# Final norm and output stores of the last stage: three column chunks and four-row operations

**Profile.** How to read it: one execution, slowest core, us unless ns; L and a number is a source line. 1 busy time by engine, 2 the same in 40 slices (tenths; PEclk the granted TensorE clock), 3 DMA queues, 4 the chain that set the end, 5 groups by cost and what they waited for, 6 DMA issues and landing times.

```text
span 2482.7 us, 44548 instructions; the slowest of 8 cores (2465.1 to 2482.7 us)
## 1 busy us (share of the span) xinstructions
PE 2280.9 (92%) x15857; PEld 1466.7 (59%) x15857; DVE 1367.0 (55%) x2725; ACT 890.7 (36%) x1632; POOL 674.0 (27%) x753
## 2 busy tenths in 40 slices
PE   4898999879998899877999999999999999999994
PEld 3477887548446565445667545555555676446773
DVE  3668434874335735884421496888888985000113
ACT  3665543652226534553121343333333332111110
POOL 0336522550003723541100130222221210110223
PEclk8999998999999999998999999999999999999997
DMA  8785788934986865846668999766655896997997
GB/s 195 151 168 107 129 160 130 121 101 136 192 157 134 193 140 98 127 120 205 153 123 173 173 193 178 165 154 158 162 145 132 184 177 123 178 152 130 174 202 153
DMA packets 83336, 381.52 MB, mean 154 GB/s; under 512 B 9904, under 2 KB 18352, under 8 KB 58032
## 3 DMA queue, kind: packets, MB, share of 16 engines
q0 software_dynamic: 43952, 283.27, 62.7%
q1 hardware_dynamic: 34560, 78.63, 11.2%
q10 hardware_dynamic: 4608, 16.78, 1.8%
HBM read 576.88 MB, written 59.85 MB: 256 GB/s over the span
## 4 chain that ended last, share of the span: by engine, by line
PE 71%; DVE 10%; issue 7%; ACT 5%; DMA 3%; POOL 1%; SPq 0%; DVEq 0%; POOLq 0%; ACTq 0%
PE psum L978 23%; PE psum L1001 12%; PE psum L922 10%; PE psum L491 7%; PE psum L860 5%; PE psum L623 5%; PE psum L683 2%; ACT L1112 1%; DMA t_xst<-xl 1%; DMA t_wslot<-w_down 1%; DVE t_caccb L1665 1%; DMA x_B<-t_mo 1%; DVE t_cacc L1673 1%; DVE t_mix L1895 1%; PE psum L1021 1%
## 5 line engine op out<-in xcount | busy, mean ns | idle before, releaser
L978 PE MATMUL psum<-t_h,t_wslot 128*128 128x324 bf16 (+2 forms) x4224 | 697.5, 326 | 3.6 <-DVE t_fa L2119 2.9
L978 PEld LDWEIGHTS psum<-t_h,t_wslot 128*128 128x128 bf16 x4224 | 410.3, 97 | 290.2 <-issue 7.0
L1001 PE MATMUL psum<-t_actT,t_wslot 128*128 128x321 bf16 (+1 forms) x1936 | 323.8, 329 | 5.8 <-DMA t_wslot<-w_down 4.1
L1506 ACT ACTIVATE t_fa<-psum,t_cpk 128x510 f32<-128x510 f32 (+2 forms) x264 | 175.9, 671 | 422.7 <-PE psum L978 313.0
L1001 PEld LDWEIGHTS psum<-t_actT,t_wslot 128*128 128x128 bf16 x1936 | 188.6, 98 | 141.4 <-issue 9.8
L922 PE MATMUL psum<-t_mix,t_wslot 128*128 128x321 bf16 (+1 forms) x1536 | 255.8, 329 | 5.0 <-ACT t_accw L1455 3.1
L922 PEld LDWEIGHTS psum<-t_mix,t_wslot 128*128 128x128 bf16 x1536 | 150.8, 98 | 108.5 <-issue 5.5
L2175 DVE TENSOR_TENSOR t_accf<-t_accf,t_sqf 128x510 f32<-128x510 f32 (+2 forms) x32 | 23.3, 730 | 322.4 <-ACT t_sqf L1534 322.4
L2108 DVE SCALAR_TENSOR_TENSOR t_fa<-psum,t_cpk,t_fa 128x510 f32<-128x510 f32 (+2 forms) x264 | 150.3, 569 | 76.9 <-ACT t_fa L1506 76.1
L2295 POOL TENSOR_TENSOR t_cacc<-t_cacc,t_caccb 128x512 f32<-128x512 f32 (+2 forms) x88 | 117.1, 1332 | 214.6 <-DVE t_caccb L1665 140.9
L2119 DVE SCALAR_TENSOR_TENSOR t_fa<-psum,t_cpk,t_fa 128x510 f32<-128x510 f32 (+2 forms) x264 | 150.4, 570 | 18.7 <-DVE t_fa L2108 0.5
(11 more groups left out here) (316 smaller groups left out, 3622.1 us busy)
## 6 DMA issues: line engine op xcount, KB each, us to landing
t_wslot<-w_up POOLq DMA_DIRECT2D x62, 1024.0 KB, 11.0
t_wslot<-w_in POOLq DMA_DIRECT2D x60, 1024.0 KB, 9.8
t_wslot<-w_down POOLq DMA_DIRECT2D x64, 704.0 KB, 8.9
t_wslot<-w_out POOLq DMA_DIRECT2D x32, 1024.0 KB, 11.2
t_wslot<-w_v POOLq DMA_DIRECT2D x16, 1024.0 KB, 9.9
t_wslot<-w_ub POOLq DMA_DIRECT2D x16, 1024.0 KB, 6.3
t_sj<-sstT POOLq DMA_DIRECT2D x32, 512.0 KB, 10.9
o_sst_s<-t_sj ACTq DMA_DIRECT2D x32, 512.0 KB, 6.7
```

The source lines that it names most:

```text
L978: o = pe.matmul(bk[:, 0:n], W[:, kk * 128:(kk + 1) * 128], h[:, k, c0:c0 + n], start=(k == 0), stop=(k == 15))
L1001: o = pe.matmul(bk[ck][:, 0:n], W[:, k * 128:(k + 1) * 128], actT[g][:, kk, c0:c0 + n], start=(kk == 0), stop=(kk == 43))
L1506: a.activation(fa[q][z][:, o0:o0 + w], pb("fconv", g, c, z, ck)[:, 2:2 + w], AF.Identity, bias=fcw[:, ch, 3:4], scale=fcw[:, ch, 2:3]).the ...
```

**Starting point.**

| | us |
|---|---|
| median of 3 runs | 2484.11 (2481.86 to 2485.22) |
| the profiled execution: its own time | 2484.28 |
| its span, slowest core (core 1) | 2482.7 |
| PE busy | 2280.9 (92%) |
| DVE busy | 1367.0 (55%) |
| ACT busy | 890.7 (36%) |
| POOL busy | 674.0 (27%) |
| chain that ended last: PE, DVE, issue, ACT, DMA | 71%, 10%, 7%, 5%, 3% |

**Computes.**

```python
x = x + rms_norm(mix, p["norm_mix_post"])
f, new_ffn_conv = conv_ffn(rms_norm(x, p["norm_ffn_pre"]), ...)   # f = (gelu(g) * u) @ w_down
x = x + rms_norm(f, p["norm_ffn_post"])
# rms_norm(f, w) = f * rsqrt(mean(f*f, features) + EPS) * w
```

**Patch.** The columns of rows 14 and 15 and of the whole final norm of group B are cut into chunks of 321, 161 and 160. ScalarE applies the weight of the norm while it evacuates a bank. VectorE multiplies four rows in one instruction, with the reciprocal root repeated over the rows. The sums take four rows each: GpSimd rows 0 to 7, VectorE rows 8 to 15. There are 12 stores, each of four rows and one chunk. The banks of the mean are used in turn, so the third mean waits for the products of the first chunk.

```diff
+LCH = [(0, 321), (321, 161), (482, 160)]
+    x1p = place(0, "x1p", [128, 12, 656])
+    x1q = place(32.5, "x1q", [128, 3, 656])
 # pe_down, group B
-            for ck, (c0, n) in enumerate(DCH[g]):
+            for ck, (c0, n) in enumerate(LCH):
...
-                    if (f, ck) == (14, 1):
-                        pe_final_mean(pe, 0)
+                    if f == 14 and ck:
+                        pe_final_mean(pe, ck - 1)
 # pe_final_mean
+        if ck == 2:
+            pe.wait_ge(dq.h, dq.of("yn", "B", 3, 0))
 # act_down
-            a.copy(fo[g][:, f, c0:c0 + n], bk)
+            if g == "A":
+                a.copy(fo[g][:, f, c0:c0 + n], bk)
+            else:
+                a.activation(fo[g][:, f, c0:c0 + n], bk, AF.Identity, scale=nfo[:, f:f + 1])
...
-            evac(14, 1)
-            act_final_rs(a, 0)
-            evac(15, 1)
-            act_final_rs(a, 1)
+            for ck in (1, 2):
+                evac(14, ck)
+                act_final_rs(a, ck - 1)
+                evac(15, ck)
+            act_final_rs(a, 2)
 # dve_down
-            v.scalar_tensor_tensor(y, y, nfo[:, f:f + 1], ps[:, CB + ck, 0:n], MUL, MUL)
+            y = fo[g][:, 4 * r:4 * r + 4, c0:c0 + n]
+            v.tensor_tensor(y, y, mk(ps[:, CB + ck % 2, 0:n], [(0, 4), (1, n)]), MUL)
+        part(14, 0)
+        part(15, 0)
+        part(14, 1)
+        yn(0, 0)
+        yn(1, 0)
+        part(15, 1)
+        yn(2, 0)
+        yn(3, 0)
+        part(14, 2)
+        y(2, 0)
+        y(3, 0)
+        yn(0, 1)
+        yn(1, 1)
+        part(15, 2)
+        yn(2, 1)
+        yn(3, 1)
+        y(2, 1)
+        y(3, 1)
+        yn(0, 2)
+        yn(1, 2)
+        for r in (2, 3):
+            yn(r, 2)
+            y(r, 2)
+    def final_add(e, r, ck):
+        c0, n = LCH[ck]
+        y = fo["B"][:, 4 * r:4 * r + 4, c0:c0 + n]
+        if r < 3:
+            return e.tensor_tensor(y, y, x1p[:, 4 * r:4 * r + 4, c0:c0 + n], ADD)
+        e.tensor_tensor(y[:, 0:3, :], y[:, 0:3, :], x1q[:, :, c0:c0 + n], ADD)
+        return e.tensor_tensor(y[:, 3, :], y[:, 3, :], FI["B"]["x1"][15][:, c0:c0 + n], ADD)
 # pool_final
+        for ck in range(3):
+            for r in range(2):
+                pl.wait_ge(dq.h, dq.of("yn", "B", r, ck))
+                final_add(pl, r, ck).then_inc(po.h, po.ev("y", "B", r, ck))
 # sync_prog
-        for ck, (c0, n) in enumerate(DCH["B"]):
-            for f in range(16):
-                ...
-                s.dma_start(out=yT["B"][f, :, c0:c0 + n], in_=fo["B"][:, f, c0:c0 + n])
+        for r, ck in ((0, 0), (2, 0), (1, 0), (3, 0), (2, 1), (3, 1), (0, 1), (1, 1), (2, 2), (0, 2), (3, 2), (1, 2)):
+            ...
+            s.dma_start(out=yT["B"][4 * r:4 * r + 4, :, c0:c0 + n].rearrange("f p c -> p f c"),
+                        in_=fo["B"][:, 4 * r:4 * r + 4, c0:c0 + n])
```

More of the change, by code:

```diff
@@ L307, in emit @@
                 "rs": place(158.4375, "rsf", [128, 642]),
-                "x1": [place(at + 2.5625 * i, "x1r", [128, 642]) for at, n in ((0, 12), (32.5, 3), (81.25, 1)) for i in range(n)]}}
+                "x1": [t[:, i, 0:642] for t, n in ((x1p, 12), (x1q, 3)) for i in range(n)] + [place(81.25, "x1r", [128, 642])]}}
     def sig(name):
@@ L1023, in pe_down @@
                     o.then_inc(mm.h, mm.ev("fo", g, f, ck))
-                    if (f, ck) == (14, 1):
-                        pe_final_mean(pe, 0)
+                    if f == 14 and ck:
+                        pe_final_mean(pe, ck - 1)
             for j in range(j0, j0 + 4):
                 wfree[j] = mm.n
-            pe_final_mean(pe, 1)
+            pe_final_mean(pe, 2)
     def pe_final_mean(pe, ck):
-        c0, n = DCH["B"][ck]
+        c0, n = LCH[ck]
         pe.wait_ge(dq.h, dq.of("accf", "B", 15, ck))
-        pe.matmul(ps[:, CB + ck, 0:n], c2048[:, :], FI["B"]["acc"][:, c0:c0 + n]).then_inc(sx.h, sx.ev("mean", "f", "B", ck))
+        if ck == 2:
+            pe.wait_ge(dq.h, dq.of("yn", "B", 3, 0))
+        pe.matmul(ps[:, CB + ck % 2, 0:n], c2048[:, :], FI["B"]["acc"][:, c0:c0 + n]).then_inc(sx.h, sx.ev("mean", "f", "B", ck))
     def tensor_prog(pe):
@@ L1526, in evac @@
         def evac(f, ck):
-            c0, n = DCH[g][ck]
+            c0, n = (LCH if g == "B" and f >= 14 else DCH[g])[ck]
             a.wait_ge(mm.h, mm.of("fo", g, f, ck))
             bk = pb("fo", g, f, ck)[:, 0:n]
-            a.copy(fo[g][:, f, c0:c0 + n], bk)
+            if g == "A":
+                a.copy(fo[g][:, f, c0:c0 + n], bk)
+            else:
+                a.activation(fo[g][:, f, c0:c0 + n], bk, AF.Identity, scale=nfo[:, f:f + 1])
             if f >= 3 and ck == 0:
@@ L1543, in act_down @@
             evac(15, 0)
-            evac(14, 1)
-            act_final_rs(a, 0)
-            evac(15, 1)
-            act_final_rs(a, 1)
+            for ck in (1, 2):
[3 more added lines that the diff above has]
+            act_final_rs(a, 2)
     def act_final_rs(a, ck):
-        c0, n = DCH["B"][ck]
-        bk = ps[:, CB + ck, 0:n]
+        c0, n = LCH[ck]
+        bk = ps[:, CB + ck % 2, 0:n]
         r = FI["B"]["rs"][:, c0:c0 + n]
@@ L2189, in part, with yn, y @@
             v.wait_ge(ae.h, ae.of("fo", g, f, ck))
[L2190 to L2195, removed]
+            acc(f, *LCH[ck], "accf", g, f, ck)
+        def yn(r, ck):
+            c0, n = LCH[ck]
+            if r == 0:
+                v.wait_ge(aq.h, aq.of("rs", "f", g, ck))
+            y = fo[g][:, 4 * r:4 * r + 4, c0:c0 + n]
+            v.tensor_tensor(y, y, mk(ps[:, CB + ck % 2, 0:n], [(0, 4), (1, n)]), MUL).then_inc(dq.h, dq.ev("yn", g, r, ck))
+        def y(r, ck):
+            v.wait_ge(x1b_in.h, x1b_in.of("all"))
+            v.wait_ge(dq.h, dq.of("yn", g, r, ck))
+            final_add(v, r, ck).then_inc(dq.h, dq.ev("y", g, r, ck))
         part(14, 0)
@@ L2199, in dve_down @@
         part(14, 1)
-        v.wait_ge(aq.h, aq.of("rs", "f", g, 0))
-        for f in range(8):
-            yn(f, 0)
+        yn(0, 0)
+        yn(1, 0)
         part(15, 1)
[L2204 to L2208, removed]
-        for f in range(16):
[L2210 to L2214, removed]
+        yn(2, 0)
[16 more added lines that the diff above has]
+    def final_add(e, r, ck):
+        c0, n = LCH[ck]
+        y = fo["B"][:, 4 * r:4 * r + 4, c0:c0 + n]
[3 more added lines that the diff above has]
+        return e.tensor_tensor(y[:, 3, :], y[:, 3, :], FI["B"]["x1"][15][:, c0:c0 + n], ADD)
     def dve_yn(v, g, f):
@@ L2678, in sync_prog @@
             s.dma_start(out=FI["B"]["x1"][f][:, :], in_=x1d["B"][f, :, :]).then_inc(x1b_in.h, x1b_in.dma("all"))
[L2679 to L2685, removed]
+        for r, ck in ((0, 0), (2, 0), (1, 0), (3, 0), (2, 1), (3, 1), (0, 1), (1, 1), (2, 2), (0, 2), (3, 2), (1, 2)):
+            c0, n = LCH[ck]
+            if r < 2:
+                s.wait_ge(po.h, po.of("y", "B", r, ck))
+            else:
+                s.wait_ge(dq.h, dq.of("y", "B", r, ck))
+            s.dma_start(out=yT["B"][4 * r:4 * r + 4, :, c0:c0 + n].rearrange("f p c -> p f c"),
+                        in_=fo["B"][:, 4 * r:4 * r + 4, c0:c0 + n]).then_inc(y_out.h, y_out.dma("B", r, ck))
         for o in (misc_out, y_out, *ya_out, x1_out, *x1b_out, cvx_out, cv_out, *st_out):
```

**Predicted.** The output stores, not an engine, were taken to bound the end: a start near 2451 to 2452 us, then packets taking 34.2 us against 29.9, plus 4.3. Likeliest 2488 us, range 2479 to 2497.

**Effect.** New time over old: 1.003, so close to no change.

| | before | after |
|---|---|---|
| median of 8 runs each, us | 2482.9 (2478.31 to 2485.22) | 2489.12 (2487.66 to 2493.6) |
| ratio | | 1.003 (95% interval 1.0021 to 1.004) |
| the profiled execution's own time | 2484.28 | 2490.74 |
| its span, slowest core | 2482.7 (core 1) | 2488.4 (core 0) |
| PE, DVE, ACT, POOL busy, us | 2280.9, 1367.0, 890.7, 674.0 | 2280.2, 1367.6, 894.5, 663.6 |

The kernel became slower, by 6.2 us of the medians. In some executions, whatever the kernel, the cores of one die show a lower granted clock and the time is some per cent longer; those are left out of every ratio here. No engine's work grew much: GpSimd lost 10.4 us, ScalarE gained 3.8, the other two stayed within 1. The packets of SyncE's queue grew by 2048 store pieces, less 16 small packets for each of the 20 stores saved.

The account below looks back on a forecast made before the run.

Parts of the forecast that it names:

- The stores, and no engine, set the end.: End of last stage: 32 output stores, 5.26 MB at 176 GB/s, take 29.9 us from first issue, ending at 2481.
- A short packet would take an estimated 75 ns where a long one took 117: Output stores: 2048 long packets at 117 ns and 4096 short at 75 take 34.2 us against 29.9, plus 4.3.
- A 1024 KB store in 8 KB packets landed at 270 GB/s, so a part of the 117 ns is by packet, not by byte.: Support for the packet estimate: that store landed in 3.9 us, so a short packet costs between half of 117 ns and all.
- The first store would not move: Start of the yTb stores: mean about 3 us sooner, four-row add some 3 us, so start stays near 2451 to 2452.
- The last store would be issued 5 to 8 us earlier and then stand in the queue.: End of the tail: fewer fixed costs and a half-width last chunk issue it 5 to 8 us earlier; it queues longer.
- The strongest way to the other side: Output queues: twelve larger stores keep them fuller, 200 GB/s at any packet size, 26.3 us, time 2480.5; no separate chance given.

**Why the prediction was right, and where steps of it were not.**

The time came out near the forecast: likeliest 2488 us, measured 2489.1. The forecast leaned only a little to that side, with 0.44 for slower by over 0.2% against 0.42 for within 0.2%.

The main cause of the 6.2 us (0.3%) is the length of the output's packets. The third chunk sends half of the output in 4096 pieces of 644 and 640 bytes in place of 2048 of 1284. The mean time that a core's stores occupy each DMA engine rose from 20.8 to 29.8 us, and the mean time from a core's first store to its end (the drain) from 28.1 to 33.2. Two kernels that differ from each other only in whether the second half's stores are cut by columns (short packets) or by rows (long packets), with 12 stores in both, took 1.0038 and 0.999 of the kernel before. How the 6.2 us divide between the drain and chance is not shown by one profiled execution of each kernel: on the slowest core TensorE's last down-projection matmul ended at 2454.1 before and at 2457.4 after.

- *The stores, and no engine, set the end.* Right on the slowest core. Before, its last sum ended 18.3 us after TensorE and the core 28.6 us after; after the change it was 13.7 and 31.0. With packets of full length and the same computation (the stores of the two short chunks joined) the ratio was 1.0004 (0.9982 to 1.0026). It did not hold for all cores: on three cores of the kernel before the end came 2.9 to 3.2 us after the last sum, and on one of these a store landed in 2.2 us in the median. There the sums set the pace.
- *A short packet would take an estimated 75 ns where a long one took 117, and the time of the packets, and with it the drain, would grow by 4.3 us.* The direction held, the sizes did not, and the sum came out near by some luck. The mean over the 8 cores was 71 ns for 644 and 640 bytes, and for a long packet 81 ns before and 91 after (110 on the slowest core before, from which the 117 was worked out). So a short packet took 0.78 of a long one of the same kernel, not 0.64, and the packet time of an engine grew by 9.0 us, twice the 4.3. The drain grew by 5.1 only, since the queue of the kernel before was not full all the time: its packets took 20.8 of the 28.1 us, those of the changed kernel 29.8 of 33.2.
- *A 1024 KB store in 8 KB packets landed at 270 GB/s, so a part of the 117 ns is by packet, not by byte.* This did not follow. On five of the eight cores of the kernel before the median of a long packet itself was 56 ns, which is 367 GB/s on 16 engines, so the 117 ns is a long packet under load. Short packets had a median of 33 ns on the two cores where it was lowest: lightly loaded, two short ones take 66 ns against 56. In the mean of the changed kernel's drain two short ones took 142 against 91.
- The Trainium skill, page "DMA: Bandwidth & Descriptors", section "Why small descriptors are slow (HBM only)", names about 3 fixed cycles per packet beside one for each 32 bytes. An estimate from that page is 44 cycles for 1284 bytes and 24 for 644, 9% more for the same bytes. The lightly loaded packets come nearer to it (66 / 56, 18% more), the loaded ones do not (142 / 91, 56% more), and there the measurement decides.
- *The first store would not move, because the 161-column group brings the mean some 3 us sooner and a four-row sum takes some 3 us.* Right: the first store left 3.1 us ahead of TensorE's end before and 3.9 after. A four-row sum took 2.7 us; the four-row product ahead of it, 1.4 us where a row took 0.5, was left out. With two chunks of 321 nothing made up for sum and product, the first store left only 0.3 us ahead and the ratio was 1.0022; with sums and stores of one row again it was 2.1 us and 1.0002.
- *The last store would be issued 5 to 8 us earlier and then stand in the queue.* This step missed. The sums do end earlier (13.7 us after TensorE's end, 18.3 before), but the last issue began 17.0 us after TensorE's end in the mean of the cores, against 18.7 before: 1.7 us earlier, and on the slowest core 3.0 us later. An issue there took up to 3.7 us, where none on the slowest core of before took more than 0.41, and stores took 12.4 us to land in the median; we read this as the full queue holding the issues back. It did not change the sum, since the queue set the end either way.
- *The strongest way to the other side, that fewer and larger stores raise the rate to 200 GB/s.* It did not come with short packets. With long ones, and the stores of the two short chunks joined, one core reached 355 GB/s over 5 us, but the one-row stores of the kernel before reached 301 over 5 us of a core too. What the other cores stored meanwhile is not known, so size is not shown to raise the rate. The best kernel of the case, 0.999 (0.998 to 0.9999), has 12 large stores with long packets; that is all that the larger operations and stores of the change were found to be worth.

Left open is why packets slow down in the drain. Long packets took 63 to 110 ns in the mean on different cores of one execution of the kernel before. The three cores that began their drain last drained in 24.3 to 24.7 us and the other five in 27.5 to 33.8. Cores that share something of the way to memory would be one explanation; it is not shown. The Trainium skill, page "HBM Reference", section "Specifications (TRN2)", says that the two cores of a pair share the bandwidth of an HBM domain. The traces do not show which cores stored at the same moment, and no run took a neighbour's stores away, so this was not tried.

**What to carry to other kernels.**

When the end of a kernel is a full store queue, cutting the last columns finer bought nothing here unless the packets kept their length: cut the computation by columns, and the stores by rows. Look at the DMA share and at the time from issue to landing before splitting stores: at a share near 0.9 and landings of 7 us the packets limited, at half share and landings of 2 us the issuing engine did. Batching rows in one instruction delays the first result by the whole batch: with two chunks of 321 columns, four-row sums and stores took 1.0022 of the kernel before and one-row ones 1.0002. And a sum that comes out near the measured time does not prove its terms: here the growth of the packet time was off by a factor of two, and slack in the old queue took up the difference.

**What the runs showed of the hardware.**

- A store issue on SyncE took 332 ns at the least with 128 partitions, and 547 to 589 ns with 64 (the kernel with stores split by partitions, core 0). The 64-partition stores went out at 0.64 us each: with 80.2 KB in a store that is 129 GB/s, at DMA engines that were busy half of the time.
- 88 matmuls of 161 columns took 6.32 us, 72 ns each, where 44 of 321 took 6.21, 141 ns each: halving the columns cost TensorE 0.1 us for the same work.
- The packet time of a kernel, in the mean of its cores, followed the packet length more than the number of stores: 18.6 to 23.6 us for 4096 long packets in 8 to 48 stores, 29.8 to 32.4 with half of the bytes in short ones. Single cores of the kernel before lie between 16.1 and 28.2 us.
